# Gated recurrence: shorter forget gates, gate groups first among the fillers, last tile crossed first, one pipeline over heads from crossing to output products

**Trace summary.** The page is one execution under the profiler, slowest core; times in us unless marked ns, Lnnn a source line. Parts: engine busy times, 40 slices in busy tenths (PEclk is TensorE's granted clock), DMA queues, the critical chain, the costliest instruction groups (busy, mean ns, idle before and its releaser), DMA issues.

```text
span 1746.3 us, 30221 instructions
## 1 busy us (share of the span) xinstructions
PE 1627.2 (93%) x12262; PEld 1496.5 (86%) x12262; DVE 1178.3 (67%) x2130; ACT 885.4 (51%) x1780; POOL 257.5 (15%) x254
## 2 busy tenths in 40 slices
PE   3998989999999789889998999999989999999987
PEld 3975989988899789669878989999988989989986
DVE  3774585367766877446666678775866678775864
ACT  3574464355555733345655334666455334565543
POOL 1112121022211021001121111112011111112011
PEclk9996989999999899869999999999999999999998
DMA  6420466534445332206317564443547554443541
GB/s 162 124 74 24 110 136 134 124 95 104 115 142 168 101 93 73 73 25 149 118 49 147 152 145 145 122 121 97 186 134 149 151 137 135 133 127 98 175 146 49
DMA packets 258084, 207.12 MB, mean 119 GB/s; under 512 B 76846, under 2 KB 250625, under 8 KB 257818
## 3 DMA queue, kind: packets, MB, share of 16 engines
q1 hardware_dynamic: 248998, 200.80, 41.6%
q10 hardware_dynamic: 8948, 4.40, 1.6%
HBM read 204.13 MB, written 1.05 MB: 117 GB/s over the span
## 4 chain that ended last, share of the span: by engine, by line
PE 65%; DVE 20%; ACT 7%; issue 3%; DMA 3%; POOL 1%; ACTq 0%; POOLq 0%; DVEq 0%
PE psum L885 62%; DVE weights_lo L1699 8%; PE psum L1018 3%; DMA weights<-in_b_w_in 2%; ACT weights_hi L1291 2%; ACT normed_hi L1384 1%; DVE normed_lo L1867 1%; DVE residual L1847 1%; DVE arena L1880 1%; ACT squares L1382 1%; DVE arena L1885 1%; DVE neg_max L2036 1%; POOL squares L2499 1%; DVE arena L1714 1%; DVE arena L1785 0%
## 5 line engine op out<-in xcount | busy, mean ns | idle before, releaser
L885 PE MATMUL psum<-normed_hi,weights_hi 128*128 128x256 f32 (+1 forms) x1872 | 562.1, 300 | 36.2 <-DVE weights_lo L1699 18.5
L885 PE MATMUL psum<-normed_lo,weights_hi 128*128 128x256 f32 (+1 forms) x1872 | 540.6, 289 | 0.0
L885 PE MATMUL psum<-normed_hi,weights_lo 128*128 128x256 f32 (+1 forms) x1872 | 539.8, 288 | 0.0
L1699 DVE TENSOR_TENSOR weights_lo<-weights,weights_hi 128x1024 fp32r<-128x1024 f32 (+1 forms) x374 | 461.0, 1274 | 79.8 <-ACT weights_hi L1291 79.6
L1291 ACT CAST weights_hi<-weights 128x1024 fp32r<-128x1024 f32 (+1 forms) x374 | 372.9, 1037 | 122.2 <-PE psum L885 74.0
L885 PEld LDWEIGHTS psum<-normed_hi,weights_hi 128*128 128x128 f32 x1872 | 361.0, 193 | 52.2 <-issue 39.8
L885 PEld LDWEIGHTS psum<-normed_lo,weights_hi 128*128 128x128 f32 x1872 | 361.5, 193 | 1.7
L885 PEld LDWEIGHTS psum<-normed_hi,weights_lo 128*128 128x128 f32 x1872 | 361.5, 193 | 0.0
L885 PE MATMUL psum<-arena 128*64 128x128 f32 (+17 forms) x2160 | 312.7, 316 | 13.9 <-issue 6.8
L885 PE MATMUL psum<-arena_rounded,weights_hi 128*128 128x256 f32 (+1 forms) x1536 | 294.2, 293 | 19.4 <-DVE arena_rounded L2015 10.1
L885 PEld LDWEIGHTS psum<-arena 64*128 64x128 f32 (+8 forms) x2160 | 224.7, 180 | 86.3 <-issue 58.3
(11 more groups left out here) (252 smaller groups left out, 1811.0 us busy)
## 6 DMA issues: line engine op xcount, KB each, us to landing
weights<-in_w_in SPq DMA_DIRECT2D x56, 1024.0 KB, 5.3
weights<-in_b_w_in SPq DMA_DIRECT2D x32, 1024.0 KB, 9.1
weights<-in_c_w_in SPq DMA_DIRECT2D x16, 1024.0 KB, 5.5
weights<-in_a_w_in SPq DMA_DIRECT2D x12, 1024.0 KB, 5.3
weights<-in_w_up SPq DMA_DIRECT2D x12, 1024.0 KB, 5.1
weights<-in_w_in SPq DMA_DIRECT2D x34, 256.0 KB, 4.6
weights<-in_a_w_in SPq DMA_DIRECT2D x32, 256.0 KB, 4.6
weights<-in_a_w_out SPq DMA_DIRECT2D x8, 1024.0 KB, 5.2
```

Of the source, the lines that this page charges most:

```text
L885: return do.matmul(out, lhsT, rhs, start=start, stop=stop, skip_group_check=True)
L1699: do.tensor_tensor(lo(p)[:, c, :], raw(p)[:, c, :], hi(p)[:, c, :].bitcast(F32), ALU.subtract) \
```

**Starting point.**

- time, median of 3: 1750.79 us (1750.77 to 1751.56)
- profiled execution: 1748.08 us, span 1746.3 us
- PE busy: 1627.2 us (93%), 12262 matmuls
- PEld busy: 1496.5 us (86%)
- DVE busy: 1178.3 us (67%)
- ACT busy: 885.4 us (51%)
- POOL busy: 257.5 us (15%)
- DMA: 207.12 MB, mean 119 GB/s
- chain that ended last: PE 65%, DVE 20%, ACT 7%, issue 3%, DMA 3%

**Reference program.**

```python
SEQ = 256; D_MODEL = 1024; N_META = 16; EPS = 1e-6
C_HEADS, C_DK, C_DV, C_CHUNK = 8, 128, 128, 64
...
def hgrn2_chunkwise(q, k, v, log_f):
    bsz, nh, _, dk = q.shape
    dv = v.shape[-1]
    causal = jnp.tril(jnp.ones((C_CHUNK, C_CHUNK), dtype=bool))

    def step(S, inp):
        q_, k_, v_, lf = inp
        A = jnp.cumsum(lf, axis=2)
        o_inter = jnp.einsum('bhtd,bhde->bhte', q_ * jnp.exp(A), S)
        dec = jnp.where(causal[..., None], A[:, :, :, None, :] - A[:, :, None, :, :], -jnp.inf)
        att = jnp.einsum('bhtd,bhtsd,bhsd->bhts', q_, jnp.exp(dec), k_)
        o = o_inter + jnp.einsum('bhts,bhse->bhte', att, v_)
        A_last = A[:, :, -1]
        S_new = jnp.exp(A_last)[..., None] * S + jnp.einsum('bhsd,bhse->bhde', k_ * jnp.exp(A_last[:, :, None] - A), v_)
        return S_new, o

    xs = (_to_chunks(q, C_CHUNK), _to_chunks(k, C_CHUNK), _to_chunks(v, C_CHUNK), _to_chunks(log_f, C_CHUNK))
    _, os_ = lax.scan(step, jnp.zeros((bsz, nh, dk, dv), jnp.float32), xs)
    return _from_chunks(os_)

def hgrn2_branch(u, w_in, lower_bound, o_gain, w_out, valid):
    bsz, lp, _ = u.shape
    q, fpre, inp, z = _split(u @ w_in, C_SIZES)
    lb = lower_bound.astype(jnp.float32)
    lf = jnp.logaddexp(jnp.log(lb), jnp.log1p(-lb) + jax.nn.log_sigmoid(fpre.astype(jnp.float32)))
    kk = -jnp.expm1(lf)
    vmask = valid[None, :, None]
    lf = jnp.where(vmask, lf, 0.0)
    kk = jnp.where(vmask, kk, 0.0)
    heads = lambda t, d: jnp.transpose(t.astype(jnp.float32).reshape(bsz, lp, C_HEADS, d), (0, 2, 1, 3))
    o = hgrn2_chunkwise(heads(jax.nn.silu(q.astype(jnp.float32)), C_DK), heads(kk, C_DK),
                        heads(inp, C_DV), heads(lf, C_DK))
    o = jnp.transpose(o, (0, 2, 1, 3))
    o = rmsnorm(o, o_gain.reshape(C_HEADS, C_DV)).reshape(bsz, lp, C_W)
    return (o * jax.nn.silu(z.astype(jnp.float32))).astype(u.dtype) @ w_out

def first_inputs(seed: int = 0) -> dict:
...
            y = hgrn2_branch(u, c_w_in[j], lower_bounds[i], c_o_gain[j], c_w_out[j], valid)
        h = h + jnp.where(valid[None, :, None], y.astype(h.dtype), 0.0).astype(h.dtype)
```

**Modification.** The forget gates: GpSimd bounds the pre-activation at -60 from below, ScalarE then works out the exponential and two logarithms (one with the lower bound as its scale), and VectorE takes two differences in place of six steps. The two drains of layer C's first part go; two fillers come before the first pair map, and gate groups precede value groups among the fillers. Tile 2 is crossed first, with the last four fillers, and its factors are prepared around the last level. Tile 1 is crossed last, in a loop of 13 steps that also holds, one or more steps behind, the squares, mean, root, gain, gate and cut of each head, and for the first four output groups the twelve products of that chunk. Those four groups hold the four projection banks meanwhile. `bound` is the exponential of the first half of `loglb`, made once in layer A0. The diff leaves out runs of removed lines, which stand in the kernel above.

```diff
...
@@ -585,9 +587,12 @@
             lay.out = out_groups(lay, "out", ("o", name), 0, N1, then, gain)
             column_panels(W, 1024, lay.f_groups)
             column_panels(W, 0, lay.q_groups)
+            column_panels(W, 3072, lay.z_groups)
             column_panels(W, 2048, lay.v_groups, per=3)
-            column_panels(W, 3072, lay.z_groups)
             column_panels(io["c_w_out"][0], 0, lay.out)
+            lay.early = lay.out[0:4]
+            for g in lay.early:
+                g.by_chunks = True
             return lay
 
         def plan_second(name, i, then, gain):
...
+                if g.opens and c in (0, middle):
+                    pe.wait_ge(lo_cut, g.panel.at, c // middle)
+                pe.wait_ge(normed_lo, g.src, c)
+                for x, (w, u) in enumerate(((w_hi, x_hi), (w_hi, x_lo), (w_lo, x_hi))):
+                    w, u = w[:, c, g.cols], u[c][:, tokens]
+                    last = c == g.chunks - 1 and x == 2
+                    i = mm(out, u, w, c == 0 and x == 0, last) if g.turned else mm(out, w, u, c == 0 and x == 0, last)
+                    if last:
+                        i.then_inc(*projected.mark(g.key))
+                    elif g.key == g.panel.end and c == middle - 1 and x == 2:
+                        i.then_inc(*half_used.mark(g.panel.at))
 
             def norm_sum(g):
                 bank = work.take(pe, g.arg)
@@ -1111,43 +1122,39 @@
                         i = mm(bank[0:META, h * META:(h + 1) * META], lhs[:, h, 0:META], rhs[:, h, 0:META])
                     i.then_inc(*pair_mapped.mark(what, 4))
 
...
+            def cross_map(which, h):
+                tgt0, yx = CROSSINGS[which][2], (Cc.y, Cc.f)[which]
+                bank = work.take(pe, "cross", which, h)
+                pe.wait_ge(dve_ready, "C", "crossing", which)
+                pe.wait_ge(pool_ready, "C", "crossing", which)
+                for si, (s0, n) in enumerate(TILES1[:which + 1]):
+                    i = mm(bank[0:n, si * P:si * P + P], yx[:, h, s0:s0 + n], yx[:, h, tgt0:tgt0 + P])
+                i.then_inc(*cross_mapped.mark(which, h))
+
+            def cross_value(which, h):
+                t = which + 1
+                bank = work.take(pe, "crossed", which, h)
+                for g in Cc.v_groups[3 * (h // 2):3 * (h // 2) + 3]:
+                    pe.wait_ge(copied_dve if g.on == "dve" else copied_act, g.key)
+                pe.wait_ge(copied_dve, "C", "pairs", 6, 3)
+                mm(bank[:, 0:P], Cc.v[:, t, h * P:h * P + P], Cc.att[:, 2 * h + t - 1, :], True, False)
+                pe.wait_ge(copied_act, "C", "cross", which, h)
+                for si, (s0, n) in enumerate(TILES1[:t]):
+                    i = mm(bank[:, 0:P], Cc.v[0:n, si, h * P:h * P + P], Cc.cross[h % 3][0:n, si * P:si * P + P],
+                           False, si == which)
+                i.then_inc(*cross_valued.mark(which, h))
 
             def hgrn_layer():
                 for g in Cc.f_groups + Cc.q_groups:
                     turn(g)
-                turn.drain()
-                fillers = Cc.v_groups + Cc.z_groups
+                fillers = Cc.z_groups + Cc.v_groups
 
                 def fill(n):
                     for g in fillers[:n]:
                         turn(g)
                     del fillers[:n]
 
+                fill(2)
                 pe.wait_ge(gated, Cc.q_groups[-1].key)
                 pe.wait_ge(act_exp, "C", "k", 7)
                 pair_maps("diagonal", Cc.k, Cc.q, True)
@@ -1157,25 +1164,30 @@
                     yy = (Cc.y, Cc.f)[li % 2]
                     pair_maps(li, yy, yy, 2 * _LEVELS[li] <= META)
                     fill(2)
...
+                for h in range(9):
+                    if h < 8:
+                        cross_map(1, h)
+                    if h >= 1:
+                        cross_value(1, h - 1)
                     fill(1)
-                turn.drain()
+                assert not fillers
                 bank = work.take(pe, "first")
                 for h in range(8):
                     i = mm(bank[:, h * META:(h + 1) * META], Cc.v[0:META, 0, h * P:h * P + P], Cc.att0[:, h, :])
                 i.then_inc(*cross_valued.mark("first"))
...
+                banks = [proj.take(pe, g.key) for g in Cc.early]
+                for x in TAIL:
+                    if x < 8:
+                        cross_map(0, x)
+                    if 0 <= x - 1 < 8:
+                        cross_value(0, x - 1)
+                    if 0 <= x - 3 < 8:
+                        bank = work.take(pe, "o mean", x - 3)
+                        pe.wait_ge(squared, "C", x - 3)
+                        mm(bank[:, 0:N1], C("ones"), Cc.f[:, x - 3, :]).then_inc(*head_summed.mark("C", x - 3))
+                    if 0 <= x - 5:
+                        for g, bank in zip(Cc.early, banks):
+                            product(g, bank, x - 5)
                 for g in Cc.out:
                     turn(g)
 
...
@@ -1368,13 +1380,17 @@
                 if g.kind == "forget":
                     fc, xc, kc = Cc.f[:, g.m, :], Cc.x1[:, g.m, :], Cc.k[:, g.m, :]
                     if lag == 1:
-                        act.wait_ge(copied_dve, g.key)
-                        soft_log(xc, fc, g.key).then_inc(*softplus.mark(g.key))
+                        act.wait_ge(pool_ready, "C", "bounded", g.m)
+                        act.wait_ge(act_step, "lower bound")
+                        do.activation(xc, fc, ACT.Exp, scale=-1.0).then_inc(*act_step.mark(g.key, "power"))
+                        act.wait_ge(act_step, g.key, "power")
+                        do.activation(Cc.y[:, g.m, :], xc, ACT.Ln, bias=1.0, scale=bound[:, g.m:g.m + 1]) \
+                            .then_inc(*act_step.mark(g.key, "numerator"))
+                        act.wait_ge(act_step, g.key, "numerator")
+                        do.activation(xc, xc, ACT.Ln, bias=1.0).then_inc(*softplus.mark(g.key))
                     if lag == 2:
                         act.wait_ge(exponent, g.key)
                         do.activation(kc, kc, ACT.Exp, bias=loglb[:, 8 + g.m:9 + g.m]).then_inc(*act_exp.mark("C", "k", g.m))
-                        act.wait_ge(dve_step, g.key, "apart")
-                        soft_log(xc, xc, (g.key, "apart")).then_inc(*softplus.mark(g.key, "apart"))
                 if g.kind in ("residual", "ple", "start") and g.arg:
                     x = xT[:, g.m, g.t0:g.t0 + g.n]
                     if lag == 0:
...
@@ -1555,51 +1573,59 @@
                     do.activation(Cc.part(xb, b, 2 * b), Cc.part(xb, b, 2 * b), ACT.Exp) \
                         .then_inc(*act_exp.mark("C", "targets", li))
 
-                factors(0)
-                for li in range(len(_LEVELS)):
...
+                    for si, (s0, n) in enumerate(TILES1[:which + 1]):
+                        i = do.copy(Cc.cross[h % 3][0:n, si * P:si * P + P], bank[0:n, si * P:si * P + P])
+                    i.then_inc(*copied_act.mark("C", "cross", which, h))
+                    work.empty(("cross", which, h), copied_act, "C", "cross", which, h)
+
+                fill(2)
+                factors(0)
+                for li in range(len(_LEVELS)):
+                    if li + 1 < len(_LEVELS):
+                        factors(li + 1)
+                    else:
+                        past(1)
+                    fill(2)
+                past(0)
+                do.preload_act_table_set("natural_log_exp_and_others")
+                for h in range(9):
+                    if h < 8:
+                        cross_copy(1, h)
                     fill(1)
...
+                opened(Cc.out[0].panel)
+                for x in TAIL:
+                    if x < 8:
+                        cross_copy(0, x)
+                    if 0 <= x - 2 < 8:
+                        c = x - 2
+                        act.wait_ge(copied_dve, "C", "first")
+                        act.wait_ge(copied_dve, "C", "crossed", 0, c)
+                        do.activation(Cc.f[:, c, :], Cc.x1[:, c, :], ACT.Square).then_inc(*squared.mark("C", c))
+                    if 0 <= x - 3 < 8:
+                        c = x - 3
+                        act.wait_ge(head_summed, "C", c)
+                        inverse_root(Cc.f[:, c, :], work.of("o mean", c)[:, 0:N1], 4 * P, "C", c)
+                        work.empty(("o mean", c), root_log, "C", c)
+                    if 0 <= x - 4 < 8:
+                        c = x - 4
+                        act.wait_ge(dve_ready, "C", "o", c)
+                        split_hi(("o", "C"), [Cc.x1[:, y, :] for y in range(DC)], [c], 0.25)
                 for g in Cc.out:
                     turn(g)
 
...
@@ -1822,23 +1848,10 @@
                         evict(g, fc)
                     if lag == 2:
                         dve.wait_ge(softplus, g.key)
-                        do.scalar_tensor_tensor(lc, fc, 0.0, xc, ALU.min, ALU.subtract) \
-                            .then_inc(*dve_step.mark(g.key, "log"))
```

(110 more changed lines are left out.)

53 lines of the change are left out of this document (2 added, 51 removed).

**Estimate beforehand.** TensorE was taken to bound most of layer C, with idle stretches. Terms 9 + 24 + 2 = 35 us, less 2 for steps waiting on one another, gave 1718 us, with 1705 to 1731 us holding it 8 times in 10.

**Effect.** Run time went down by 1.5%.

The changed kernel took 1725.54 us (median of four executions, 1722.51 us the fastest) against 1750.78 us before: ratio 0.9851, with an interval of 0.9826 to 0.9875, so 1.5% faster. One of the four took 3843.95 us and is left out of the ratio; the other three lie between 1722.51 and 1728.37 us, with 1722.71 us in the middle. The profiled execution took 1728.37 us, 19.7 us less than the profiled execution before.

A forecast was written before the change was run, and what follows sets the result against it.

The forecast's parts named there:

- the shorter forget gates: Forget stage of layer C: fewer VectorE and ScalarE steps per gate return most TensorE idle time, 9 us with a little clock.
- the drains: Drains in layer C: the change was to give 2 us more from them.
- the rebuilt end of the layer: Layer C after the levels: about 89 us before, about 65 us after, so 24 us less.
- the 2 us that it took off for steps that wait on one another: Deduction of 2 us from the summed gain of 35 us, for steps that wait on one another.
- the rival at 1756 us: 13 steps one engine after another at halved clock, about 5 us each, loop 65 us, VectorE late from gate groups; no chance given.
- The forecast's parts before: Layer C's end before: two crossings 22.33 and 28.49 us, preparation about 11, normalisation 13, four of eight output groups 12.
- The 13-step loop: End of layer C: loop set by ScalarE at about 2.3 us a step, so 30 us, hiding four output groups.
- four hidden groups: Four of the eight output groups, 12 us before (24 matmuls of about 125 ns issue interval each), hidden in the 13-step loop.
- a late panel: End of layer C: opening the third output panel late may cost 3 us.

**Why the prediction was right in sum and wrong in its terms.**

The forecast was 1718 us, 33 us less, and the kernel took 1725.54 us, 25 us less, inside the stated range. The main cause of the gain is the kind that was forecast, the removal of time in which TensorE waited for other engines or ran at a lowered clock, but its parts had other sizes. In the profiled layer C, which became 24.2 us shorter, the shorter forget gates gave 16.35 us, the drains 1.4 us and the rebuilt end of the layer 16.5 us, and the levels between them took 10 us back. That the gates gave 7 us more than forecast while the end gave 7.5 us less is luck. What is left of the miss is the levels, which the sum put at nothing; the 2 us that it took off for steps that wait on one another were far too little for them.

- **The forget gates: forecast 9 us "with a little clock" and 2 us for the drains, measured 16.35 us and 1.4 us.** With the shorter gates alone, the kernel took 1731.94 us against 1750.34 us for the kernel before in the same comparison, ratio 0.9888. The idle time was sized nearly right (10.15 us), but the clock was not. The granted clock of that stretch was 0.89 before and 1.00 after, and the same products took 6.2 us less of TensorE's time. The trace of the kernel before has 0.86 in each 12 us window from 564 to 612 us, so this could have been read ahead. The page "TensorE: Matmul & The Clock Gate" of the Trainium skill, section "What's actually happening", gives 1.2 GHz for an engine that was idle and 2.4 GHz for a busy one. The trace of this stretch agrees: after the waits of 2.83 and 3.03 us for weights, products were spaced by 0.227 us, and later by 0.125 us. The last section has a stretch in which a busy engine was at the low clock, and there the measurement decides.

- **The levels: forecast unchanged, measured 10 us longer.** The steps from the first to the last pair map went from 67.90 to 77.95 us. That is the main reason why the gain fell short. VectorE evicts every gate group, and its program had the eviction of the level's last filler ahead of the product that makes the next level's factor. It therefore waited for TensorE to finish that filler, and TensorE then waited 1.8 us for eviction and product. The five waits on this product came to 8.2 us, where four had come to 4.4 us before. The other 6.2 us are busy time at a lower clock: the stretch was granted 0.93 in place of 1.00, and three of the pair maps took 5.96 us instead of 4.33 us. With that product put ahead of the last eviction, and nothing else moved, the stretch took 69.8 us and the kernel 1715.93 us, ratio 0.9792 against the kernel before; with the value groups first again the stretch took 71.1 us and the kernel 1716.92 us. The sum never asked which engine evicts the groups that were moved up; only the rival at 1756 us spoke of a VectorE late from the gate groups, and left about 3 us for it. The page "TensorE: Matmul & The Clock Gate" of the Trainium skill, section "Architectural detail: the array is 16× 32×32, not 1× 128×128", says that ScalarE and VectorE take their instructions strictly in order. The trace agrees: VectorE idled 1.32 us ahead of an eviction while a factor product that needed nothing more from TensorE stood right behind it.

- **The end of the layer: forecast 24 us, measured 22.5 us, of which 6 us were only moved.** The forecast's parts before (22.33, 28.49, 11, 13 and 12 us) add up to 87 us and not to 89, so its own terms give 22 us. The 11 us put down to preparing the crossing factors held two fillers, 6 us of TensorE's work, and only 5.25 us of idle time; the change does those fillers ahead of the levels, where the sum did not charge them. For the same work the end is 16.5 us shorter. The part that went best is the crossing of tile 2: 28.49 us by itself at a clock of 0.50 before, and 27.70 us together with four fillers of 3 us at 1.00 now. The whole last stretch lost 7.1 us of TensorE's idle time; the rest came from the clock, 0.87 after 0.81. Which change of order (tile 2 first, factors prepared around the last level, the loop over heads) carries how much was not tried apart.

- **The 13-step loop: forecast 30 us at ScalarE's pace with four output groups hidden in it, measured 34.86 us at TensorE's pace with nothing hidden.** TensorE was busy for 33.55 us of it and ScalarE for 14.98 us. The small float32 products of crossing and mean alone took 3.2 us a step at half clock, where ScalarE's pace was put at 2.3 us. The forecast had said of the normalisation before that it kept TensorE hardly busy, but the window it read has TensorE busy for 7.22 of 12.30 us, and this work went into the loop. With the four output groups taken out of the loop and run behind it the loop took 25.11 us, at a clock of 0.50 throughout, and the kernel 1721.76 us, ratio 0.9834, no different from 0.9851; layer C took 223.99 us against 224.07. So the 12 us that the forecast counted for four hidden groups, less 3 us for a late panel, came to nothing. Inside, the groups made the loop 9.75 us longer. Behind it, TensorE waited 4.34 us for the third panel, its products were then spaced by 0.227 us for about 5 us, and VectorE and ScalarE, with two residual sums, the next layer's normalised parts and a cut panel, took 6.5 us a pair of groups; so four groups less saved 8.1 us there. Of the rival, steps one after another at a halved clock, the half clock came true in the first half of the loop, but not its 5 us a step: when the output products came in, the clock rose and a step took 3.9 falling to 2.7 us.

**What to carry to other kernels.**

Before moving groups of products among other work, ask which engine evicts each of them and what stands behind that eviction in its program; a producer that the next stage waits for belongs ahead of the eviction of a group that is still being computed. Count idle time at a lowered clock more than once: closing waits of 2 to 3 us gave 10 us of idle time and 6 us of clock on top. And before hiding products under an earlier stage, look whether TensorE is idle there, and at what paces the stage that they come from: where TensorE is already busy, at half clock or not, the products only move, and where another engine paces the later stage, taking products out of it saves less than their own time.

**What the runs showed of the hardware that had not been expected.**

A TensorE that the profile records as busy without a break can stand at half clock. While the kernel before crossed tile 2, its 96 records of float32 products of 128 columns kept the engine busy for 28.48 of 28.49 us at a granted clock of 0.50, behind a wait of 1.56 us:

```profile
732.71:761.20 28.49, 28.48 (x96) 19.90 (x96) 3.03 (x10) 3.63 (x17) 0.00 (x0) 0.50 0.00 0
```

The changed kernel shows that no wait is needed for this. TensorE is recorded as busy for all of the 27.70 us up to 723.94 us, at a clock of 1.00, the last 10 us with float32 products of the crossing of tile 2 and no filler between them. One microsecond into the loop the clock is at 0.50, still without a wait:

```profile
723.00:724.00 1.00, 1.00 (x11) 0.96 (x11) 0.06 (x1) 0.00 (x0) 0.00 (x0) 1.00 0.00 0
724.00:725.00 1.00, 1.00 (x6) 0.65 (x4) 1.00 (x2) 0.47 (x2) 0.00 (x0) 0.66 0.00 0
725.00:726.00 1.00, 1.00 (x4) 0.62 (x4) 1.00 (x2) 0.00 (x0) 0.00 (x0) 0.50 0.00 0
```

So the same crossing of tile 2 ran at 0.50 in one kernel and at 1.00 in the other, and what decides it no run here separates. The ends of matmuls in these records are modelled, so short gaps between them need not show. Waits of 1.67 to 1.80 us did not always lower the clock either: of the four such waits in the changed kernel's levels, three were followed by a pair map at 5.96 us and one, of 1.80 us, by 4.33 us.
